# Weighted sums three ticks behind the scores, six probability buffers, and forget sums and query transposes moved inside a projection group

## The chip, the cores and the metric

The kernel runs on the eight NeuronCores of one Trainium2 chip, each core on its own rows of the output. The metric is the time of one execution on the device in microseconds (us), that of the slowest core. TensorE (PE in the rows; PEld is its weight load) multiplies matrices into PSUM, ScalarE (ACT) and VectorE (DVE) read PSUM and write SBUF, GpSimd (POOL) and SyncE (SP) start most of the DMAs. Every engine works through its own queue in order, and the engines wait for one another through semaphores.

## The reference, cut to what matters

```python
h = rmsnorm(x, norm_g); proj = h @ w_in            # x: 8192 x 2048, w_in: 2048 x 6664
logf = log_sigmoid(f_logit + b_f)                  # 8 heads
cT   = cumsum(logf)                                # over the sequence
s    = einsum('bqhd,bkhd->bhqk', q_block, k) * 128**-0.5
s    = where(k_pos <= q_pos, s + c[q] - c[k], -inf)
y_fox = einsum('bhqk,bkhd->bqhd', softmax(s), v) * silu(fox_gate)
y = concat([y_conv, y_fox, y_mem]); out = rmsnorm(x + y @ w_out, final_g)
```

There are a gated convolution group (`y_conv`), an attention with forget gates over eight heads of 128 (`y_fox`) and a cross attention into 256 memory tokens (`y_mem`). The change concerns `y_fox` alone.

## The kernel before

Core c owns the query tiles c, c+8, ..., c+56 of 128 rows (NJ = 8). A first part of about 440 us makes the queries, the gates, the convolution group and the memory group of these 1024 rows. The second part, about 1310 us, is the one that the change touches. Every core makes all keys and values itself, in 16 blocks of 512 rows (NCH = 16).

**Stages.** Stage n, from 0 to 16, does two things at once on TensorE. It projects block n: twelve groups V(i,cg) (four row tiles by three column pieces of 384, 384 and 264), then eight groups K(h), one per head. And it runs the attention of block c = n-1. Stage 16 has the output projection in place of V and K: 32 groups W(j,ncg) of 512 columns, four for each of the eight query tiles. Each group is 16 matmuls in eight parts of two, into one of two PSUM banks `pm`, which the groups use in turn: `GI` gives each group its number gi, its bank is gi % 2, and its first matmul waits until `s_ev` says that all groups up to gi-2 are evacuated by VectorE.

**Ticks.** The attention of a block is cut into ticks (h, p, kt): head, piece of the query tiles, key tile. There are 64 ticks in a block while more than four query tiles are live (n up to 8), else 32. A tick has scores S (one matmul of 128 times w columns into one of two banks `pS`), the exponential P on ScalarE (two instructions where p = 0, the diagonal piece, else one), for p = 0 the mask on VectorE (line 1171), and w weighted sums PV (129 columns each, line 986) into `pO`. After four ticks VectorE adds `pO` to `O` (lines 1152, 1160). In slot T(u) TensorE issues S of tick u and PV of tick u-2. S of tick t waits for the exponential of tick t-2 (`s_ex`), PV for its own exponential and mask (`s_ex`, `s_mk`), the exponential of tick t for PV of tick t-4, whose buffer of four it takes (`s_pv`).

**Order.** `slots_of(n)` writes one list of slots per stage, by hand; every engine walks the same list and does its share of each slot. Between the parts of the projection it spreads the T slots evenly by column counts, and among them stand:

- SQ: ScalarE squares a piece of 1024 columns of x for the row norms (line 251), 8 a stage, waiting for its load.
- Z: after the last part of K(1), two fp32 matmuls over the 64 log forget gates give running sums and totals (lines 960, 961); VectorE copies them (1114) and makes the biases of the next stage's exponentials in 11 small instructions (1117 to 1135).
- YR, YD, Y: in odd stages from 3 to 15, and once in stage 16, a query tile is finished: divided and gated on VectorE (1195, 1203), then, after the last part of V(3,0) (in stage 16 of W(6,1)), transposed by eight matmuls (1015) and copied over its queries in `qT` (1209).

Z and Y have group numbers of their own, so they take a bank in turn like a group does, and their copies count in `s_ev`.

Of the kernel before, what the change touches and what calls it, by code (L numbers as in the profile page):

```python
# [17 lines left out]
NJ = 8  # L18
# [7 lines left out]
NCH = 16  # L26
GW = 256
# [53 lines left out]
def slots_of(n):  # L81

    proj = []
    if n < NCH:
        for i in range(4):
            for cg in range(3):
                proj += [(2 * VG[cg][1], ("V", i, cg, part)) for part in range(8)]
        for h in range(H):
            proj += [(2 * 512, ("K", h, part)) for part in range(8)]
    if n == NCH:  # L90
        for j in range(NJ):
            for ncg in range(4):
                proj += [(2 * 512, ("W", j, ncg, part)) for part in range(8)]
    total = sum(cost for cost, _ in proj)
    if n == NCH:
        total = total * 55 // 100
    nt = len(ticks_of(n - 1)) + 3 if 1 <= n <= NCH else 0
    out = []
    u = 0
    done = 0  # L100
    for cost, slot in proj:
        while u < nt and (u + 0.5) * total <= done * nt:
            out.append(("T", u))
            u += 1
        out.append(slot)
        done += cost
        if slot[0] == "W":
            _, j, ncg, part = slot
            if (j, ncg, part) == (4, 3, 7):
                out.append(("YR", NJ - 1))  # L110
            if j == 5 and part in (3, 7):
                out.append(("YD", NJ - 1, 2 * ncg + part // 7))
            if (j, ncg, part) == (6, 1, 7):
                out.append(("Y", NJ - 1))
            if j >= 1 and (ncg, part) == (0, 5):
                out.append(("FN", j - 1))
        elif slot[0] == "V":
            _, i, cg, part = slot
            if part == 7 and cg in (0, 2) and n + 1 < NCH:
                out.append(("SQ", 8 * (n + 1) + 2 * i + cg // 2))  # L120
            if n >= 3 and n % 2 == 1:
                g = (n - 3) // 2
                if (i, cg, part) == (0, 0, 5):
                    out.append(("YR", g))
                if part == 3 and 1 <= 3 * i + cg <= 8:
                    out.append(("YD", g, 3 * i + cg - 1))
                if (i, cg, part) == (3, 0, 7):
                    out.append(("Y", g))
        else:
            _, h, part = slot  # L130
            if (h, part) == (0, 3):
                out.append(("LC",))
            if (h, part) == (1, 7):
                out.append(("Z",))
            if (h, part) == (3, 7):
                out.append(("FA",))
            if (h, part) == (4, 7) and n + 1 < NCH:
                out.append(("RS", n + 1))
    while u < nt:
        out.append(("T", u))  # L140
        u += 1
    if n == NCH:
        out.append(("FN", NJ - 1))
    return out
# [6 lines left out]

GI = {}
for _n in range(NCH + 1):
    for _s in SLOTS[_n]:
        if _s[0] == "V" and _s[3] == 7:
            GI[("V", _n, _s[1], _s[2])] = len(GI)
        elif _s[0] == "K" and _s[2] == 7:
            GI[("K", _n, _s[1])] = len(GI)
        elif _s[0] == "Z":
            GI[("Z", _n)] = len(GI)  # L160
        elif _s[0] == "Y":
            GI[("Y", _s[1])] = len(GI)
        elif _s[0] == "W" and _s[3] == 7:
            GI[("W", _s[1], _s[2])] = len(GI)

# [12 lines left out]
def build_nc():  # L178
# [32 lines left out]
    with es:  # L211
# [584 lines left out]
        with p4:  # L796
# [3 lines left out]
            P = [at(f"P_{i}", [128, 512], BF16, A_P + 1024 * i) for i in range(4)]  # L800
# [53 lines left out]
            s_yr, s_y = sem("s_yr"), sem("s_y")  # L854
# [67 lines left out]
            def p4_tensor(e):  # L922
                for n in range(NCH + 1):
                    x_, c = xT[n % 2], n - 1
                    for slot in SLOTS[n]:
                        if slot[0] == "V":
# [3 lines left out]
                            if part == 0:  # L930
                                if i == 0 and cg == 0:
                                    e.wait_ge(d_xT[n % 2], 32 * (n // 2 + 1))
                                    if n == 0:
                                        e.wait_ge(s_fdP, 16)
                                        e.wait_ge(s_wf, 1)
                                if gi >= 2:
                                    e.wait_ge(s_ev, gi - 1)
                            for k in (2 * part, 2 * part + 1):
                                inst = e.matmul(out=pm[gi % 2][:, 0:w], lhsT=x_[:, k, i * 128:(i + 1) * 128], rhs=wv[:, k, c0:c0 + w],  # L939
                                                start=(k == 0), stop=(k == 15))  # L940
                            if part == 7:
                                inst.then_inc(s_mm, 1)
                        elif slot[0] == "K":
                            _, h, part = slot
                            gi = GI[("K", n, h)]
                            if part == 0:
                                e.wait_ge(s_ev, gi - 1)
                                if n == 0 and h == 0:
                                    e.wait_ge(s_fdA, 8)
                                    e.wait_ge(s_fdP, 24)  # L950
# [5 lines left out]
                        elif slot[0] == "Z":  # L956
                            gi = GI[("Z", n)]
# [4 lines left out]
                                     start=True, stop=True).then_inc(s_mm, 1)  # L962
                        elif slot[0] == "T":
# [11 lines left out]
                            if 0 <= u - 2 < len(TICKS[c]):  # L975
                                h, p, kt = TICKS[c][u - 2]
                                j0, w = pieces_of(c)[p]
                                t = TB[c] + u - 2
                                e.wait_ge(s_ex, t + 1)
                                if p == 0:  # L980
                                    e.wait_ge(s_mk, diag_no(c, u - 2) + 1)
                                if kt == 0 and t // 4 >= 2:
                                    e.wait_ge(s_rs, t // 4 - 1)
                                for s in range(w):
                                    bk, c0 = oslot(w, s)
                                    inst = e.matmul(out=pO[t // 4 % 2][:, bk, c0:c0 + 129], lhsT=P[t % 4][:, s * 128:(s + 1) * 128],  # L986
                                                    rhs=V[c % 2][:, kt, h, :], start=(kt == 0 and c0 == 0), stop=(kt == 3),
                                                    skip_group_check=True)
                                inst.then_inc(s_pv, 1)
                        elif slot[0] == "W":  # L990
                            _, j, ncg, part = slot
                            gi = GI[("W", j, ncg)]
                            if part == 0:
                                e.wait_ge(s_ev, gi - 1)
                                if ncg == 0 and j == 0:
                                    e.wait_ge(d_y5, 32)
                                    e.wait_ge(d_wo, 16 * 7)
                                    e.wait_ge(d_wo6, 16)
                                if ncg == 0 and j == NJ - 1:
                                    e.wait_ge(s_ev, GI[("Y", j)] + 1)  # L1000
# [7 lines left out]
                        elif slot[0] == "Y":  # L1008
                            g = slot[1]
                            gi = GI[("Y", g)]  # L1010
# [5 lines left out]
                            inst.then_inc(s_mm, 1)  # L1016

            def p4_scalar(e):
# [7 lines left out]
                for n in range(NCH + 1):  # L1026
                    c = n - 1
                    for slot in SLOTS[n]:
# [27 lines left out]
                        elif slot[0] == "T" and slot[1] < len(TICKS[c]):  # L1056
# [7 lines left out]
                            if t >= 4:  # L1064
                                e.wait_ge(s_pv, t - 3)
                            r_ = rstd4[:, c, kt:kt + 1]
                            if p == 0:
                                inst = e.activation(out=P[t % 4][:, 0:128], in_=pS[t % 2][:, 0:128], func=AF.Exp, bias=bdg[c % 2][:, kt, h:h + 1], scale=r_)  # L1068
                                if w > 1:
                                    inst.then_inc(s_exd, 1)  # L1070
                                    inst = e.activation(out=P[t % 4][:, 128:128 * w], in_=pS[t % 2][:, 128:128 * w], func=AF.Exp,  # L1071
                                                        bias=bnd[c % 2][:, kt, h:h + 1], scale=r_)
                            else:
                                inst = e.activation(out=P[t % 4][:, 0:128 * w], in_=pS[t % 2][:, 0:128 * w], func=AF.Exp,  # L1074
# [3 lines left out]
            def p4_vector(e):  # L1078
# [7 lines left out]
                for n in range(NCH + 1):  # L1086
                    c = n - 1
                    for slot in SLOTS[n]:
# [22 lines left out]
                        elif slot[0] == "Z":  # L1111
                            gi = GI[("Z", n)]
                            e.wait_ge(s_mm, gi + 1)
                            e.tensor_copy(out=zs[:].rearrange("p a i h -> p (a i h)"), in_=pm[gi % 2][:, 0:64]).then_inc(s_ev, 1)  # L1114
                            cum, tot = zs[:, 0], zs[:, 1]
                            e.wait_ge(s_ev, gi + 1)
# [22 lines left out]
                        elif slot[0] == "T":  # L1139
                            u = slot[1]  # L1140
                            if 0 <= u - 3 < len(TICKS[c]) and TICKS[c][u - 3][2] == 3:
                                h, p, kt = TICKS[c][u - 3]
                                j0, w = pieces_of(c)[p]
                                t = TB[c] + u - 3
                                po = pO[t // 4 % 2]
                                if u - 3 == 3:
# [15 lines left out]
                            if 0 <= u - 1 < len(TICKS[c]) and TICKS[c][u - 1][1] == 0:  # L1162
# [7 lines left out]
                                p_ = P[t % 4][:, 0:128]  # L1170
# [25 lines left out]
                        elif slot[0] == "YD":  # L1196
                            _, g, h = slot
                            if h == 0:
                                e.wait_ge(d_gt, 16 * (g + 1))
                                e.wait_ge(s_yr, g + 1)  # L1200
                                if g >= 1:
                                    e.wait_ge(s_mm, GI[("Y", g - 1)] + 1)
                            e.scalar_tensor_tensor(out=yb[:, h, :], in0=O[:, g, h, 0:128], scalar=yrec[:, h:h + 1], in1=gt[:, h, :],
                                                   op0=ALU.mult, op1=ALU.mult).then_inc(s_y, 1)
                        elif slot[0] == "Y":
                            g = slot[1]
                            gi = GI[("Y", g)]
                            e.wait_ge(s_mm, gi + 1)
                            e.tensor_copy(out=qT[:, :, g * 128:(g + 1) * 128],
                                          in_=pm[gi % 2][:].bitcast(BF16).rearrange("p (h t) -> p h t", t=128)).then_inc(s_ev, 1)  # L1210
# [61 lines left out]
```

## Time and profile before

| | |
|---|---|
| median of 3 runs | 1784.27 us (1780.07 to 1978.37) |
| profiled execution | 1779.47 us |
| its span on the slowest core (7) | 1777.9 us |
| spans of the eight cores | 1759.5 to 1777.9 us |
| TensorE busy, share of the span | 91% |
| ScalarE, VectorE busy | 51%, 43% |

The profiled execution's own time is its span and 1.6 us around it. Idle time of TensorE in the rows is counted from the modelled end of the matmul before, which lies some time after the moment at which the next one could have started.

### The profile page before, as it was taken

To read this page: it belongs to the slowest core of one execution; us is meant where nothing else is said; L and a number is where in the kernel's file an instruction comes from. 1 tells how busy PE (TensorE), PEld (TensorE's weight loads), DVE (VectorE), ACT (ScalarE), POOL (GpSimd) and SP (SyncE) were. 2 spreads that over 40 slices of the span, in tenths; PEclk is the share of its full clock that TensorE was granted. 3 is DMA by queue.
4 is the path that set the end of the run, shared out by engine and by line. 5 is a ranking of instruction groups with operands and counts; after the bars stand their busy time and mean duration, and the time that the engine had idled before them with its cause. 6 is when DMAs were issued, how large, how long until landed. Compare 5 with 4: busy or idle time off the path is not lost.

```text
span 1777.9 us, 32898 instructions; the slowest of 8 cores (1759.5 to 1777.9 us)
## 1 busy us (share of the span) xinstructions
PE 1622.7 (91%) x10992; PEld 976.4 (55%) x10992; DVE 755.6 (43%) x1809; ACT 909.6 (51%) x1832; POOL 97.2 (5%) x125
## 2 busy tenths in 40 slices
PE   1798799976499999999999999999999999999998
PEld 1454587433356565665656565665655656555443
DVE  3416993944124333433433343333334334334443
ACT  3520123434227777777777686765655645442332
POOL 0012300001300000000000000000000000001000
PEclk9999699998699999999999999999999999999999
DMA  9666946534823223231415052341523523726532
GB/s 249 190 114 143 203 84 131 131 71 124 231 45 104 57 88 71 79 84 61 108 43 124 21 149 42 103 106 44 143 53 97 132 51 110 139 52 153 166 140 105
DMA packets 51855, 192.96 MB, mean 109 GB/s; under 512 B 8048, under 2 KB 12784, under 8 KB 44144
## 3 DMA queue, kind: packets, MB, share of 16 engines
q0 software_dynamic: 13792, 65.54, 21.4%
q1 hardware_dynamic: 33456, 121.12, 20.9%
q10 hardware_dynamic: 4448, 4.19, 0.7%
q8 instruction: 98, 1.61, 0.4%
q14 instruction: 61, 0.50, 0.1%
HBM read 243.79 MB, written 12.58 MB: 144 GB/s over the span
## 4 chain that ended last, share of the span: by engine, by line
PE 83%; DMA 7%; DVE 3%; issue 3%; ACT 2%; POOL 1%; DVEq 0%; SPq 0%; ACTq 0%; POOLq 0%
PE pm L952 24%; PE pm L939 24%; PE pmm L591 8%; PE pO L986 7%; PE pS L973 7%; PE pm L1004 6%; PE pmm L585 5%; DMA wb<-w_pack 2%; DMA xp<-x_all 2%; DMA xb<-x_own 2%; DMA xp<-w_in 1%; PE pmm L594 1%; DMA gscr<-gfs 1%; DVE acc L703 1%; ACT hb L606 1%
## 5 line engine op out<-in xcount | busy, mean ns | idle before, releaser
L939 PE MATMUL pm<-wv,xT 128*128 128x384 bf16 (+1 forms) x3072 | 515.7, 310 | 33.4 <-DVE V L1104 33.4
L952 PE MATMUL pm<-xT,wk 128*128 128x512 bf16 x2048 | 506.1, 380 | 6.4 <-DVE zs L1114 6.1
L1068 ACT ACTIVATE P<-pS,bdg,rstd 128x128 bf16<-128x128 f32 x512 | 235.2, 459 | 317.4 <-PE pS L973 208.9
L939 PEld LDWEIGHTS pm<-wv,xT 128*128 128x128 bf16 x3072 | 286.5, 98 | 149.6 <-issue 35.3
L952 PEld LDWEIGHTS pm<-xT,wk 128*128 128x128 bf16 x2048 | 184.3, 98 | 158.7 <-issue 9.9
L986 PE MATMUL pO<-V,P 128*128 128x129 bf16 x2304 | 256.8, 221 | 12.9 <-DVE P L1171 12.6
L1071 ACT ACTIVATE P<-pS,bnd,rstd 128x384 bf16<-128x384 f32 (+2 forms) x448 | 265.7, 593 | 0.0
L986 PEld LDWEIGHTS pO<-V,P 128*128 128x128 bf16 x2304 | 188.5, 98 | 135.2 <-issue 24.1
L973 PE MATMUL pS<-qT,KT 128*128 128x384 bf16 (+3 forms) x768 | 250.3, 326 | 6.1 <-ACT P L1071 5.9
L1074 ACT ACTIVATE P<-pS,bnd,rstd 128x384 bf16<-128x384 f32 (+2 forms) x256 | 170.5, 676 | 88.7 <-PE pS L973 73.3
L1110 DVE CAST KT<-pm 128x512 bf16<-128x512 f32 x128 | 88.5, 692 | 266.3 <-PE pm L952 266.3
L1104 DVE TENSOR_SCALAR V<-pm,rstd 128x384 bf16<-128x384 f32 (+1 forms) x192 | 109.8, 572 | 212.3 <-PE pm L939 178.3
L591 PE MATMUL pmm<-hTo,wb 128*128 128x512 bf16 x768 | 174.8, 385 | 11.3 <-DVE hTo L728 9.0
L1171 DVE TENSOR_TENSOR P<-P,dmask 128x128 bf16<-128x128 bf16 x512 | 109.0, 221 | 176.1 <-ACT P L1068 174.7
L703 DVE SCALAR_TENSOR_TENSOR acc<-uext,convw,acc 128x1024 f32<-128x1024 f32 x120 | 164.5, 1371 | 10.4 <-DVE uext L776 0.2
L251 ACT ACTIVATE xp<-xp 128x1024 f32<-128x1024 f32 x128 | 135.3, 1057 | 35.6 <-DMA xp<-x_all 35.3
L591 PEld LDWEIGHTS pmm<-hTo,wb 128*128 128x128 bf16 x768 | 75.3, 99 | 101.0 <-issue 18.2
L973 PEld LDWEIGHTS pS<-qT,KT 128*128 128x128 bf16 x768 | 75.7, 99 | 73.7 <-issue 12.1
L1160 DVE SCALAR_TENSOR_TENSOR O<-O,fac,pO 128x387 f32<-128x387 f32 (+2 forms) x176 | 94.8, 539 | 0.9 <-PE pO L986 0.8
L585 PE MATMUL pmm<-wb,hTo 128*128 128x256 bf16 x768 | 86.7, 278 | 3.5 <-DMA wb<-w_pack 3.5
L585 PEld LDWEIGHTS pmm<-wb,hTo 128*128 128x128 bf16 x768 | 76.4, 100 | 13.7 <-issue 3.7
L907 POOL DMA_DIRECT2D xT<-x_t x30 | 15.9, 536 | 1039.3 <-PE pm L952 1039.3
(131 smaller groups left out, 926.2 us busy)
## 6 DMA issues: line engine op xcount, KB each, us to landing
xp<-x_all SPq DMA_DIRECT2D x128, 512.0 KB, 4.7
xT<-x_t POOLq DMA_DIRECT2D x32, 1024.0 KB, 15.9
wb<-w_pack POOLq DMA_DIRECT2D x44, 512.0 KB, 8.4
xp<-w_in SPq DMA_DIRECT2D x32, 512.0 KB, 6.6
xb<-x_own SPq DMA_DIRECT2D x8, 1024.0 KB, 14.9
xo<-x_own SPq DMA_DIRECT2D x8, 1024.0 KB, 6.3
out<-obuf SPq DMA_DIRECT2D x16, 512.0 KB, 2.6
wv<-w_out POOLq DMA_DIRECT2D x8, 512.0 KB, 19.4
```

Of the source, the lines that this page charges most:

```text
L251: e.activation(out=xp[it % 3][:], in_=xp[it % 3][:], func=AF.Square, accum_out=ssq[:, t // 4 % 2, 2 * (t % 4) + half:2 * (t % 4) + half + ...
L585: inst = e.matmul(out=pm_[:, 0:GW], lhsT=hTo[:, k, t * 128:(t + 1) * 128], rhs=w_[:, k, :], start=(k == 0), stop=(k == 15))
L591: inst = e.matmul(out=pm_[:], lhsT=w_[:, k, t * 128:(t + 1) * 128], rhs=hTo[:, k, qc * 512:(qc + 1) * 512], start=(k == 0), stop=(k == 15))
L703: cv.inc(e.scalar_tensor_tensor(out=a_ct, in0=uext[:, ct, :, 2 + k:130 + k], scalar=convw[:, ct, k:k + 1], in1=a_ct, op0=ALU.mult, op1=ALU ...
L939: inst = e.matmul(out=pm[gi % 2][:, 0:w], lhsT=x_[:, k, i * 128:(i + 1) * 128], rhs=wv[:, k, c0:c0 + w], start=(k == 0), stop=(k == 15))
L952: inst = e.matmul(out=pm[gi % 2][:], lhsT=wk[:, k, h * 128:(h + 1) * 128], rhs=x_[:, k, :], start=(k == 0), stop=(k == 15))
L973: e.matmul(out=pS[t % 2][:, 0:128 * w], lhsT=KT[c % 2][:, h, kt * 128:(kt + 1) * 128], rhs=qT[:, h, j0 * 128:(j0 + w) * 128], start=True, ...
L986: inst = e.matmul(out=pO[t // 4 % 2][:, bk, c0:c0 + 129], lhsT=P[t % 4][:, s * 128:(s + 1) * 128], rhs=V[c % 2][:, kt, h, :], start=(kt == ...
L1068: inst = e.activation(out=P[t % 4][:, 0:128], in_=pS[t % 2][:, 0:128], func=AF.Exp, bias=bdg[c % 2][:, kt, h:h + 1], scale=r_)
L1071: inst = e.activation(out=P[t % 4][:, 128:128 * w], in_=pS[t % 2][:, 128:128 * w], func=AF.Exp, bias=bnd[c % 2][:, kt, h:h + 1], scale=r_)
L1074: inst = e.activation(out=P[t % 4][:, 0:128 * w], in_=pS[t % 2][:, 0:128 * w], func=AF.Exp, bias=bnd[c % 2][:, kt, h:h + 1], scale=r_)
L1104: e.tensor_scalar_mul(out=V[n % 2][:, i, 3 * cg:3 * cg + nh, 0:128], in0=pm[gi % 2][:, 0:nh * 128].rearrange("p (h d) -> p h d", d=128), s ...
```

## The change

1. `LAG = 3`: PV of tick u-3, not u-2, stands in slot T(u), and the addition of `pO` to `O` moves one slot too (u-4 for u-3). The mask stays at u-1. A stage has one T slot more, so all T slots of a stage lie a little differently among its parts.
2. `NPB = 6`: six probability buffers of 512 columns for four; the exponential of tick t waits for PV of tick t-6. The two new ones lie in SBUF behind the small tiles.
3. Z moves from the end of K(1) to the middle (after part 3) of K(2), and Y from the end of V(3,0) to its middle, in stage 16 from the end of W(6,1) to its middle. Both lose their group numbers: they use the bank that the group around them doesn't, and have semaphores of their own (`s_zm`, `s_zev`, `s_ytr`, `s_yev`). The next group in that bank, K(3), V(3,1) or W(6,2), waits for the copy besides `s_ev`.

```diff
+LAG = 3
+NPB = 6
...
-    nt = len(ticks_of(n - 1)) + 3 if 1 <= n <= NCH else 0
+    nt = len(ticks_of(n - 1)) + LAG + 1 if 1 <= n <= NCH else 0
...
-            if (j, ncg, part) == (6, 1, 7):
+            if (j, ncg, part) == (6, 1, 3):
                 out.append(("Y", NJ - 1))
...
-                if (i, cg, part) == (3, 0, 7):
+                if (i, cg, part) == (3, 0, 3):
                     out.append(("Y", g))
...
-            if (h, part) == (1, 7):
+            if (h, part) == (2, 3):
                 out.append(("Z",))
...
-        elif _s[0] == "Z":
-            GI[("Z", _n)] = len(GI)
-        elif _s[0] == "Y":
-            GI[("Y", _s[1])] = len(GI)
...
+def ybank(g):
+
+    return (GI[("V", 2 * g + 3, 3, 0)] if g < NJ - 1 else GI[("W", 6, 1)]) + 1
...
+                                if (i, cg) == (3, 1) and n >= 3 and n % 2 == 1:
+                                    e.wait_ge(s_yev, (n - 3) // 2 + 1)
...
+                                if h == 3:
+                                    e.wait_ge(s_zev, n + 1)
...
-                            gi = GI[("Z", n)]
+                            gi = GI[("K", n, 2)] + 1
                             e.wait_ge(s_ev, gi - 1)
                             e.wait_ge(s_l, 2 * n + 2)
...
-                            if 0 <= u - 2 < len(TICKS[c]):
-                                h, p, kt = TICKS[c][u - 2]
+                            if 0 <= u - LAG < len(TICKS[c]):
+                                h, p, kt = TICKS[c][u - LAG]
...
-                                if ncg == 0 and j == NJ - 1:
-                                    e.wait_ge(s_ev, GI[("Y", j)] + 1)
+                                if (j, ncg) == (6, 2):
+                                    e.wait_ge(s_yev, NJ)
...
-                            if t >= 4:
-                                e.wait_ge(s_pv, t - 3)
+                            if t >= NPB:
+                                e.wait_ge(s_pv, t - NPB + 1)
...
-                                if u - 3 == 3:
+                                if u - LAG - 1 == 3:
                                     e.wait_ge(s_fac, c + 1)
```

TensorE at Z in stage 3, before. The names: `pm` projection, `pS` scores, `pO` weighted sums, `lc` log forget gates; numbers behind a name tell its buffer. The first row is the last half of K(1), and K(2) begins at the row that waits for `s_ev`.

```order
L952 MATMUL pm_1<-xT_1_56,wk_1_53 128x512 x4
L960 MATMUL pm_0<-lc_1_126,uinc_1_44 128x32 [waits s_ev,s_l]
L961 MATMUL pm_0<-lc_1_126,onesf_1_45 128x32
L973 MATMUL pS_1<-qT_1_52,KT_0_110 128x512 [waits s_ex]
L986 MATMUL pO_1<-V_0_112,P_3_118 128x129 [waits s_ex]
L986 MATMUL pO_1<-V_0_112,P_3_118 128x129 x2
L952 MATMUL pm_1<-xT_1_56,wk_1_53 128x512 [waits s_ev]
L952 MATMUL pm_1<-xT_1_56,wk_1_53 128x512 x3
L973 MATMUL pS_0<-qT_1_52,KT_0_110 128x512 [waits s_ex]
L986 MATMUL pO_0<-V_0_112,P_0_115 128x129 [waits s_ex,s_mk,s_rs]
```

TensorE at the same place, after: Z stands between two halves of K(2).

```order
L960 MATMUL pm_0<-xT_1_56,wk_1_53 128x512 x4
L968 MATMUL pm_1<-lc_1_128,uinc_1_44 128x32 [waits s_ev,s_l]
L969 MATMUL pm_1<-lc_1_128,onesf_1_45 128x32
L981 MATMUL pS_0<-qT_1_52,KT_0_110 128x384 [waits s_ex]
L994 MATMUL pO_0<-V_0_112,P_1_116 128x129 [waits s_ex,s_mk]
L994 MATMUL pO_0<-V_0_112,P_1_116 128x129 x3
L960 MATMUL pm_0<-xT_1_56,wk_1_53 128x512 x4
```

What moved: before, K(1)'s last half in `pm_1`, Z in `pm_0` and K(2) in `pm_1` again stand one behind the other. Now Z goes to `pm_1`, the bank of K(1), while K(2) fills `pm_0`, and half a group lies between Z and K(3).

VectorE at the same place, before: the evacuation of K(1), the copy of Z and the first of its small instructions.

```order
L1160 SCALAR_TENSOR_TENSOR O_1_114<-O_1_114,fac_0_132,pO_0 128x3x129
L1110 CAST KT_1_111<-pm_1 128x512 [waits s_mm]
L1114 COPY zs_1_127<-pm_0 128x64 [waits s_mm]
L1117 COPY suf_1_128<-zs_1_127 128x8 [waits s_ev]
L1118 TENSOR_TENSOR tmpx_1_129<-zs_1_127,nsel_1_50 128x32
```

VectorE, after, from the evacuation of K(1) to the copy of Z.

```order
L1118 CAST KT_1_111<-pm_1 128x512 [waits s_mm]
L1179 TENSOR_TENSOR P_1_116<-P_1_116,dmask_1_46 128x128 [waits s_exd]
L1168 SCALAR_TENSOR_TENSOR O_1_114<-O_1_114,fac_0_134,pO_1 128x3x129 [waits s_pv]
L1179 TENSOR_TENSOR P_2_117<-P_2_117,dmask_1_46 128x128 [waits s_exd]
L1122 COPY zs_1_129<-pm_1 128x64 [waits s_zm]
L1125 COPY suf_1_130<-zs_1_129 128x8 [waits s_zev]
```

What moved: two masks and an addition to `O` now stand between the evacuation of K(1) and Z. In both, the 11 small instructions follow the copy without a mask among them, and a mask follows them.

TensorE at Y in stage 16, before, from the last part of W(6,1) on: `yb` is the gated tile.

```order
L1004 MATMUL pm_0<-wv_1_54,ym5_1_144 128x512 x4
L1015 MATMUL pm_1<-ident_1_43,yb_1_120 128x128 [waits s_ev,s_y]
L1015 MATMUL pm_1<-ident_1_43,yb_1_120 128x128 x7
L1004 MATMUL pm_0<-O_1_114,yc5_1_143 128x512 [waits s_ev]
L1004 MATMUL pm_0<-O_1_114,yc5_1_143 128x512 x3
```

TensorE, after, from the middle of W(6,1) on.

```order
L1012 MATMUL pm_1<-wo7_1_141,qT_1_52 128x512
L1023 MATMUL pm_0<-ident_1_43,yb_1_122 128x128 [waits s_ev,s_y]
L1023 MATMUL pm_0<-ident_1_43,yb_1_122 128x128 x7
L1012 MATMUL pm_1<-wv_1_54,qT_1_52 128x512 x4
L1012 MATMUL pm_1<-wv_1_54,ym5_1_146 128x512 x4
L1012 MATMUL pm_0<-O_1_114,yc5_1_145 128x512 [waits s_ev,s_yev]
```

What moved: the transposes take `pm_0`, the bank of W(6,0), eight matmuls earlier than they did, and W(6,2) waits for their copy.

## Rows read from the trace of the kernel before

**Rows 1.** The page: the span, and the chain that ended last by engine.

```profile
span 1777.9 us, 32898 instructions; the slowest of 8 cores (1759.5 to 1777.9 us)
...
PE 83%; DMA 7%; DVE 3%; issue 3%; ACT 2%; POOL 1%; DVEq 0%; SPq 0%; ACTq 0%; POOLq 0%
```

**Rows 2.** Cores: span and granted clock, the shortest and the longest core.

```profile
core 3: 1759.5 us, clock 0.980
...
core 7: 1777.9 us, clock 0.973
```

**Rows 3.** Windows of core 7, columns in the first line.

```profile
core 7: us, PE busy (x) PEld busy (x) DVE busy (x) ACT busy (x) POOL busy (x), PEclk, DMA share, GB/s
880.00:920.00 40.00, 38.16 (x294) 24.19 (x291) 17.21 (x57) 29.72 (x60) 0.00 (x0) 1.00 0.24 74
...
1520.00:1560.00 40.00, 34.13 (x244) 22.57 (x243) 12.51 (x42) 21.46 (x50) 4.12 (x8) 0.96 0.96 180
```

**Rows 4.** Waits of TensorE, core 7, 490 to 1778 us: sum, times, longest.

```profile
PE pO L986 <- DVE P L1171: 12.6, 16, 1.5
PE pm L952 <- DVE zs L1114: 6.1, 14, 0.6
PE pS L973 <- ACT P L1071: 5.9, 2, 3.1
PE pm L939 <- DVE V L1104: 3.0, 7, 0.4
PE pm L1004 <- DVE xo L1179: 0.5, 1, 0.5
```

**Rows 5.** Timeline at Z of stage 3: start, duration, instruction, idle before it.

```profile
742.75 0.33 PE L973 MATMUL pS<-qT,KT 128*128 128x384 bf16 x1
...
743.94 0.38 PE L973 MATMUL pS<-qT,KT 128*128 128x512 bf16 x1
...
744.33 1.03 PE L952 MATMUL pm<-xT,wk 128*128 128x512 bf16 x4
...
745.46 0.69 DVE L1110 CAST KT<-pm 128x512 bf16<-128x512 f32 x1 [3.41 <-PE pm L952]
...
746.07 0.21 DVE L1114 COPY zs<-pm 128x64 f32<-128x64 f32 x1
...
746.30 1.02 PE L952 MATMUL pm<-xT,wk 128*128 128x512 bf16 x4 [0.19 <-DVE zs L1114]
...
748.17 0.23 DVE L1171 TENSOR_TENSOR P<-P,dmask 128x128 bf16<-128x128 bf16 x1
...
748.65 0.39 PE L986 MATMUL pO<-V,P 128*128 128x129 bf16 x4 [1.12 <-DVE P L1171]
```

**Rows 6.** Timeline at Y of stage 15.

```profile
1616.18 0.61 PE L1015 MATMUL pm<-ident,yb 128*128 128x128 bf16 x8
1616.45 0.62 DVE L1104 TENSOR_SCALAR V<-pm,rstd 128x384 bf16<-128x384 f32 x1 [1.29 <-PE pm L939]
...
1617.22 1.46 PE L939 MATMUL pm<-wv,xT 128*128 128x384 bf16 x8 [0.43 <-DVE V L1104]
```

**Rows 7.** Timeline of stage 16 around W(6,1) and Y.

```profile
1743.69 2.48 DVE L1190 SCALAR_TENSOR_TENSOR obuf<-xo,sso,fgrep 128x1024 f32<-128x1024 f32 x2 [0.79 <-ACT sso L1055]
1744.31 1.03 PE L1004 MATMUL pm<-O,yc 128*128 128x512 bf16 x4
...
1746.04 1.03 PE L1004 MATMUL pm<-wv,qT 128*128 128x512 bf16 x4
1746.09 0.68 DVE L1179 TENSOR_TENSOR xo<-pm,xo 128x512 f32<-128x512 f32 x1
...
1748.87 1.02 PE L1004 MATMUL pm<-O,yc 128*128 128x512 bf16 x4 [0.50 <-DVE xo L1179]
```

**Rows 8.** The page's costliest groups: the squares, busy, mean ns, idle before.

```profile
L251 ACT ACTIVATE xp<-xp 128x1024 f32<-128x1024 f32 x128 | 135.3, 1057 | 35.6 <-DMA xp<-x_all 35.3
```

**Rows 9.** Timeline: TensorE's wait for ScalarE at 1545 us.

```profile
1544.98 0.27 PE L973 MATMUL pS<-qT,KT 128*128 128x256 bf16 x1 [3.08 <-ACT P L1071]
```

More of the change, by code:

```diff
@@ L799, in build_nc @@
             O = at("O_1", [128, NJ, H, 129], F32, A_O)
-            P = [at(f"P_{i}", [128, 512], BF16, A_P + 1024 * i) for i in range(4)]
+            P = [at(f"P_{i}", [128, 512], BF16, A_P + 1024 * i if i < 4 else A_SM + 2112 + 1024 * (i - 4)) for i in range(NPB)]
             gt = at("gt_1", [128, H, 128], BF16, A_GT)
@@ L961, in p4_tensor @@
                             e.matmul(out=pm[gi % 2][:, 32:64], lhsT=ones_f[:], rhs=lc[:].rearrange("p i h -> p (i h)"),
-                                     start=True, stop=True).then_inc(s_mm, 1)
+                                     start=True, stop=True).then_inc(s_zm, 1)
                         elif slot[0] == "T":
@@ L985, in p4_tensor @@
                                     bk, c0 = oslot(w, s)
-                                    inst = e.matmul(out=pO[t // 4 % 2][:, bk, c0:c0 + 129], lhsT=P[t % 4][:, s * 128:(s + 1) * 128],
+                                    inst = e.matmul(out=pO[t // 4 % 2][:, bk, c0:c0 + 129], lhsT=P[t % NPB][:, s * 128:(s + 1) * 128],
                                                     rhs=V[c % 2][:, kt, h, :], start=(kt == 0 and c0 == 0), stop=(kt == 3),
@@ L1009, in p4_tensor @@
                             g = slot[1]
-                            gi = GI[("Y", g)]
+                            gi = ybank(g)
                             e.wait_ge(s_ev, gi - 1)
@@ L1111, in p4_vector @@
                         elif slot[0] == "Z":
-                            gi = GI[("Z", n)]
-                            e.wait_ge(s_mm, gi + 1)
-                            e.tensor_copy(out=zs[:].rearrange("p a i h -> p (a i h)"), in_=pm[gi % 2][:, 0:64]).then_inc(s_ev, 1)
+                            gi = GI[("K", n, 2)] + 1
+                            e.wait_ge(s_zm, n + 1)
+                            e.tensor_copy(out=zs[:].rearrange("p a i h -> p (a i h)"), in_=pm[gi % 2][:, 0:64]).then_inc(s_zev, 1)
                             cum, tot = zs[:, 0], zs[:, 1]
-                            e.wait_ge(s_ev, gi + 1)
+                            e.wait_ge(s_zev, n + 1)
                             zv.inc(e.tensor_copy(out=suf[:, 3, :], in_=tot[:, 3, :]))
@@ L1140, in p4_vector @@
                             u = slot[1]
-                            if 0 <= u - 3 < len(TICKS[c]) and TICKS[c][u - 3][2] == 3:
-                                h, p, kt = TICKS[c][u - 3]
+                            if 0 <= u - LAG - 1 < len(TICKS[c]) and TICKS[c][u - LAG - 1][2] == 3:
+                                h, p, kt = TICKS[c][u - LAG - 1]
                                 j0, w = pieces_of(c)[p]
-                                t = TB[c] + u - 3
+                                t = TB[c] + u - LAG - 1
                                 po = pO[t // 4 % 2]
-                                if u - 3 == 3:
+                                if u - LAG - 1 == 3:
                                     e.wait_ge(s_fac, c + 1)
```

24 lines of the change are left out of this document (12 added, 12 removed).

## The prediction, made before the changed kernel had run

> **What bounds the kernel now.** I read the page's chain first: TensorE carries 83% of the chain that ended last [rows 1]. The DMA share of it belongs to the first part of the program, which the change leaves alone. The windows then say how full TensorE is in the second part: 38.16 of 40 us at 880 to 920, at a granted clock of 1.00, the 2.4 GHz level [rows 3]. ScalarE is busy for 29.72 us of the same 40 and VectorE for 17.21, so neither is the bound on average; they can only hold TensorE up at single places. So the change can win what TensorE idles in the second part, and lose what new waits bring there. The waits of TensorE list that idle time: five kinds, 12.6 + 6.1 + 5.9 + 3.0 + 0.5 = 28.1 us [rows 4]. In the lists of cores 0, 3 and 5 the first, fourth and fifth sum are the same to the tenth and the second is 5.5 or 6.1; only the wait for ScalarE differs. The spans differ by 18.4 us [rows 2], so the waits that the change aims at don't make the difference between cores, and a gain should come to all of them alike.
>
> **A wait costs more than its row says.** The idle time in a row begins at the modelled end of the matmul before. One matmul of 512 columns lasts 0.38 us, four in a row 1.03 us, so they start (1.03 - 0.38) / 3 = 0.217 us apart [rows 5], and the next could have started 0.38 - 0.217 = 0.163 us ahead of that end. Each wait of [rows 4] therefore cost about 0.16 us more than is shown. That is an estimate from those two rows; I take it for all kinds.
>
> **Waits for the mask (PV at line 986, 12.6 us in 16).** Stage 3 shows how the long ones arise. VectorE evacuates K(1) from 745.46, copies Z at 746.07, makes its small instructions, and only at 748.17 masks the tick whose PV TensorE wants to issue; PV starts at 748.65 after 1.12 us of idle time [rows 5]. Two things change here. PV gets one more tick, and a tick is 743.94 - 742.75 = 1.19 us long [rows 5]. And the evacuation of K(1), 746.07 - 745.46 = 0.61 us, no longer stands directly ahead of Z. The longest such wait is 1.5 us [rows 4], with the hidden part 1.66 us, against 1.19 + 0.61 = 1.80 us. So I expect all 16 to go: 12.6 + 16 x 0.163 = 15.2 us. The bounds are that the shift to three ticks alone works (the longest keeps 1.66 - 1.19 = 0.47 us; 16 like it would be 7.5 us that stay) and that all goes. I take all, since 1.80 is above 1.66. The waits of ScalarE for a buffer are no term: it has slack wherever TensorE is the bound.
>
> **Waits at Z (line 952, 6.1 us in 14).** Before, Z's two matmuls are short, so K(2) asks at once for the bank that K(1) just filled, and waits for its evacuation: 0.19 us at 746.30 in stage 3 [rows 5], up to 0.6 us elsewhere [rows 4]. After, Z takes the bank of K(1) half a group later, and K(3) asks for it another half group, eight matmuls or 8 x 0.217 = 1.7 us, after Z. The copy needs 746.30 - 746.07 = 0.23 us [rows 5] once VectorE comes to it, and the longest thing that can stand before it is one addition to `O`. I expect no wait: 6.1 + 14 x 0.163 = 8.4 us won. Z's own matmuls cost the same wherever they stand.
>
> **Waits at Y (line 939, 3.0 us in 7).** The same pattern: at 1616.45 VectorE begins to evacuate V(3,0), and V(3,1) starts only at 1617.22 after 0.43 us [rows 6]. After, the transposes stand four parts earlier, in the bank of V(2,2). V(3,1) waits for their copy (0.68 us on VectorE); the eight matmuls between them take 8 x (1.46 - 0.30) / 7 = 1.3 us [rows 6] (0.30 us being about what one lasts), so it hides, though with 0.5 us to spare it is the tightest place of the seven stages. Won: 3.0 + 7 x 0.163 = 4.1 us.
>
> **Y in stage 16 (line 1004, 0.5 us once).** W(6,2) loses its wait of 0.50 us [rows 7] and 0.16 us. But here the new place has a price. Y wants the bank of W(6,0) after four parts of W(6,1), that is at 1746.04, when the fifth part starts in this trace; VectorE is still at the two long instructions of the row norm until 1746.09 and then evacuates W(6,0) for 0.68 us [rows 7]. TensorE waits there in order, with the rest of W(6,1) behind: 1746.77 - 1746.04 = 0.7 us, about 0.8 with the semaphore. So this term is 0.66 - 0.8 = -0.1 us.
>
> **Waits for ScalarE (line 973, 5.9 us in 2).** S of tick t waits for the exponential of tick t-2, before and after: there are still two `pS` banks. One of the two waits is the 3.08 us at 1544.98 [rows 9], in the window in which the DMA engines are 0.96 busy [rows 3]: ScalarE stands at a square whose piece of x is late. Neither the lag nor the buffers touch that. I count 0, with bounds of 6.2 us won (ticks and loads happen to fall apart) and the same again lost.
>
> **The squares against the shifted ticks.** Each of 112 squares in stages 1 to 14 takes 1.057 us of ScalarE [rows 8]. The ticks around them move by up to one part, 2 x 0.166 = 0.33 us [rows 6]. Today no wait is shown that isn't the late load's. If the backlog after a square now reached S of the second tick behind it, it could cost up to 0.33 us each, 37 us in all; the nearest row, today's list [rows 4], says 0. ScalarE has a quarter of its time free [rows 3] and each stage only has a few squares close before a tick. I take 1 us.
>
> **Sum.** 15.2 + 8.4 + 4.1 - 0.1 - 1 = 26.6 us. The profiled execution's own time is 1779.47 us, which gives 1752.9 us. Of the three runs shown, the median, 1784.27 us, and the lowest, 1780.07 us, lie 4.8 and 0.6 us above the profiled one; the third is far off and not used. I add the mean of the two, 2.7 us: 1755.6, say **1755 us**, 1.6% under the median. A change of this kernel can be told from none at about 2%.
>
> **The clock, a rule against the row.** In the window with waits of 1.17 us and less the granted clock is 1.00 [rows 3], and the one window shown below that, 0.96, holds the late loads, which stay; so I count nothing for the clock. The Trainium skill (TensorE: Matmul & The Clock Gate, "A second HAM failure mode: psum-queue depth-cycling") says that small idle times of TensorE between groups of matmuls can themselves send its clock down and up again. By that rule the change would give back clock too; the row leaves room for at most 0.04 x 40 = 1.6 us in that window, and the sum would be 28.2 us in place of 26.6.
>
> **The rivals.**
> First, ScalarE takes over part. TensorE runs closer to it, and at the squares S waits for the exponential of two ticks ago. For it: the ScalarE queue is full to three quarters with 1.057 us lumps in it. Against it: no such wait is shown now. At 0.1 us per square, 11 us come back: about 1766 us.
> Second, the waits move and nothing is won: each engine arrives earlier at a later place where it waits as long. For it: VectorE does the same work, and its block of Z is as long as before. Against it: TensorE's time between the waits is gapless, and the masks gain a whole tick. 1782 us.
> Third, the other side, slower. The same mechanism as the first at its full price: a square now lies a part closer ahead of a tick's exponential, and each of the 112 costs up to 0.33 us. It decides from 27.6 / 112 = 0.25 us per square on; at 0.33 us it gives 1782 + 37 - 28 = 1791 us. For it: all squares stand behind the last part of a group, and the list puts a T slot right behind more of them than before. Against it: [rows 4], and it would need nearly every square.
> Fourth, more is won: the two waits at the late loads go as well and the base is the lower run. The other terms without the new waits are 15.2 + 8.4 + 4.1 + 0.7 = 28.4 us: 1780.07 - 28.4 - 6.2 = 1745 us.
> That the change doesn't do what it says I rule out from the order of instructions: the moves are there.
>
> **How the numbers follow.** Forecast as above 0.70; part given back 0.13; nothing won 0.06; slower than before 0.04; more won 0.07. The range of 8 in 10 takes the forecast with its bounds (up to half of the 7.5 us of mask waits stay, 2.7 us of uncertainty in the base either way, the late loads up to 6 us either way) and most of the first rival: 1747 to 1770 us. Below 2% from 1784.27 lies 1748.6 us: the forecast reaches that only when the base is the lower run and the fourth case helps, 0.07. Slower by over 2% (1820 us) needs more than any case gives: 0.01. Within 2%: 0.92.
>
> **What the profile after would show.** TensorE's waits for the mask at the weighted sums, for Z's copy at the key groups and for the evacuation at the value groups: each gone, or under 1 us together. One new wait of about 0.8 us, less the hidden 0.16, ahead of the transposes in stage 16. The waits for ScalarE at S still there, few and near 1545 us. TensorE's busy time nearly as before, its span some 26 us shorter, on every core. I am wrong in the mask term if PV still waits for VectorE after Z; in the term of the squares if S waits in many places for exponentials with a square just ahead; and in the whole account if the waits go and the span does not shrink, which would mean that the gaps were not on the path.

## The result: 1756.9 us, 1.3% less

The changed kernel takes 1756.88 us (median of 4 runs, 1756.14 to 1757.67); its ratio to the kernel before is 0.9871, 95% interval 0.9856 to 0.9885. Predicted were 1755 us, within 1747 to 1770. All ratios here, and the median of 1780.07 us that is used below for the kernel before, are of undisturbed runs alone, since some runs of most versions fall into a state in which a die is slower. The profiled execution took 1756.14 us. A gain of 1.3% is below the 2% that the prediction names, but the interval excludes 1, and the finer measure below shows it on every core.

The page's span and chain (of core 1, now the slowest), to set beside [rows 1], and a window of core 7, to set beside [rows 3]:

```profile
span 1754.6 us, 32919 instructions; the slowest of 8 cores (1738.7 to 1754.6 us)
...
PE 83%; DMA 8%; ACT 2%; DVE 2%; issue 2%; POOL 1%; SPq 0%; DVEq 0%; ACTq 0%; POOLq 0%
```
```profile
880.00:920.00 40.00, 39.96 (x295) 24.12 (x294) 16.60 (x55) 29.91 (x63) 0.00 (x0) 1.00 0.15 47
```

The window that showed 38.16 us of TensorE before now shows 39.96; VectorE and ScalarE are about as busy there as they were (16.60 and 29.91 us for 17.21 and 29.72). The waits of TensorE on core 7 from 490 us on (sum, times, longest) answer to [rows 4]:

```profile
PE pS L981 <- ACT P L1079: 5.8, 8, 2.0
PE pm L1012 <- DMA wv<-w_out: 1.3, 1, 1.3
PE pm L1023 <- DVE xo L1187: 0.8, 1, 0.8
PE pO L994 <- DVE P L1179: 0.4, 2, 0.2
PE pS L981 <- ACT P L1076: 0.2, 1, 0.2
```

Of 12.6 us for the mask 0.4 is left; the waits for `zs` and for the evacuation of V are off the list. Three things are new. One is a wait of 0.8 us ahead of the transposes of stage 16, as expected. One is 1.3 us for the load of the output weights, which TensorE now reaches earlier (cores 1 and 7 have it, the others don't). The third is among the nine waits for the exponential in the first and the last line: four of them stand at late loads of x, as before, and five of 0.16 to 0.18 us are new. At Z of stage 3 on core 1, which runs 3 us behind core 7 there (start, duration; compare [rows 5]):

```profile
744.36 1.03 PE L960 MATMUL pm<-xT,wk 128*128 128x512 bf16 x4
...
745.86 0.23 DVE L1122 COPY zs<-pm 128x64 f32<-128x64 f32 x1 [1.44 <-PE pm L969]
...
745.98 1.03 PE L960 MATMUL pm<-xT,wk 128*128 128x512 bf16 x4
...
747.98 0.22 DVE L1179 TENSOR_TENSOR P<-P,dmask 128x128 bf16<-128x128 bf16 x1
...
748.35 0.39 PE L994 MATMUL pO<-V,P 128*128 128x129 bf16 x4
```

VectorE is free when Z's sums come (it waited 1.44 us for them). Its block of small instructions still holds the mask up until 747.98, but PV at 748.35 starts without a wait. The transposes of stage 16, on core 1 too (compare [rows 7]), wait for the evacuation that ends 0.26 us before them:

```profile
1722.44 0.68 DVE L1187 TENSOR_TENSOR xo<-pm,xo 128x512 f32<-128x512 f32 x1
...
1723.38 0.61 PE L1023 MATMUL pm<-ident,yb 128*128 128x128 bf16 x8 [0.82 <-DVE xo L1187]
```

**A finer measure.** The first part of the program varies by several us between cores and runs. So I also take, per core, the time from the first matmul of K(0) in stage 0 to the last of the output projection, and its mean over eight cores, in the profiled execution of each version. Before it is 1274.3 us, after 1250.6 us: 23.7 us less, with single cores within 3.5 us of either mean, so that no core of the one comes near a core of the other. It agrees with 1780.07 - 1756.88 = 23.2 us and is called the second part below. It is one execution of each version, and the late loads of x differ in each, so a difference of 1 or 2 us of it may be chance.

### The profile page after: what moved, and what is told of

It reads as the page before. It is cut to its first block, busy times and chain, and to the rows that moved or that the text cites. A ratio compares the mean times of both kernels' runs of the same rounds, so it can differ in the third digit from the quotient of the medians.

```text
span 1754.6 us, 32919 instructions; the slowest of 8 cores (1738.7 to 1754.6 us)
## 1 busy us (share of the span) xinstructions
PE 1618.0 (92%) x10992; PEld 975.9 (56%) x10992; DVE 756.7 (43%) x1809; ACT 904.3 (52%) x1832; POOL 95.8 (5%) x125
## 4 chain that ended last, share of the span: by engine, by line
PE 83%; DMA 8%; ACT 2%; DVE 2%; issue 2%; POOL 1%; SPq 0%; DVEq 0%; ACTq 0%; POOLq 0%
PE pm L945 24%; PE pm L960 23%; PE pmm L595 8%; PE pO L994 7%; PE pS L981 7%; PE pm L1012 6%; PE pmm L589 5%; DMA wb<-w_pack 2%; DMA wv<-w_out 2%; DMA xb<-x_own 2%; DMA xp<-w_in 1%; DMA xp<-x_all 1%; PE pmm L598 1%; DMA gscr<-gfs 1%; DVE acc L707 1%
```

## The experiments

### The parts one by one

Lag 3 and six buffers alone, in the kernel before (all the edits of points 1 and 2 of the change, none of point 3; two of its lines are shown):

```diff
-                            if 0 <= u - 2 < len(TICKS[c]):
+                            if 0 <= u - LAG < len(TICKS[c]):
-    nt = len(ticks_of(n - 1)) + 3 if 1 <= n <= NCH else 0
+    nt = len(ticks_of(n - 1)) + 4 if 1 <= n <= NCH else 0
```

> The kernel before with lag 3 and six buffers alone; Z and Y stay at the ends of their groups. Theory A (the terms of the prediction add up): the mask waits of 15.2 us go, all but up to 0.47 us at the longest, 1 us comes back at the squares; 13 to 14 us less than before, ratio 0.992 to 0.993, and the waits at zs (6.1 us in 14) and V (3.0 us in 7) stay in the list. Theory B (lag and Z overlap: without the move of Z the small instructions still hold the mask up for longer than a tick): some 3 to 7 us of waits for the mask stay, 7 to 11 us less, ratio 0.994 to 0.996. Theory C (the lag only moves the waits to S, through ScalarE): the mask waits go and waits for the exponential of 5 us and more come, ratio above 0.996.

Measured: ratio 0.9921 (0.9901 to 0.9942), second part 14.9 us less. Its waits on core 7:

```profile
PE pS L975 <- ACT P L1073: 7.1, 8, 2.3
PE pm L954 <- DVE zs L1116: 3.7, 12, 0.6
PE pm L941 <- DVE V L1106: 1.7, 4, 0.4
```

No wait for the mask is left. It looks like theory A, but the waits at `zs` and V fell too (6.1 us in 14 and 3.0 us in 7 before), which the lag can't do. The shifted placement of the ticks is part of this run, and the next ones show that it matters.

Z alone, and Y alone, each with its own semaphores as in the change (the line that moves Z is shown; Y moves as in the change):

```diff
-            if (h, part) == (1, 7):
+            if (h, part) == (2, 3):
                 out.append(("Z",))
```

> The kernel before with Z moved into K(2), in the other bank, alone; lag 2, four buffers, Y as before. Theory A: 8.4 us less (ratio 0.995), the waits at zs gone, those for the mask as they were, 12.6 us in 16. Theory B (overlap): the evacuation of K(1) no longer stands ahead of Z on VectorE, so each of the eight mask waits above 1 us shrinks by up to 0.61 us as well: 10 to 13 us less, ratio 0.993 to 0.9945, mask waits 7 to 8 us. Rival: VectorE's block of Z now collides with a mask in the middle of K(2), the mask waits grow, ratio 0.997 or more.

> The kernel before with Y moved into V(3,0) and into the middle of W(6,1), in the other bank, alone. My sum: 4.1 us less from the seven waits at V, 0.1 us more in stage 16: 4 us less, ratio 0.9975 to 0.998, within the noise of the runs; the list should lose V (3.0 us in 7) and gain one wait of 0.8 us ahead of the transposes of stage 16. Rival (V(3,1) waits for the copy of the transposes instead): a new wait at that place in the seven stages and a ratio of 1.000.

Measured: Z 0.9920 (0.9905 to 0.9936), second part 11.0 us less; Y 0.9987 (0.9975 to 0.9998), 3.0 us less. The mask's wait with Z, then the same with Y and Y's new wait:

```profile
PE pO L988 <- DVE P L1173: 9.3, 16, 0.9
```
```profile
PE pO L993 <- DVE P L1178: 13.7, 19, 1.5
...
PE pm L1022 <- DVE xo L1186: 0.8, 1, 0.8
```

Z takes its own waits and 3.3 us of the mask's with it, and the longest of these falls from 1.5 to 0.9 us, about the 0.61 us of the evacuation. That is theory B, with less of the mask gone than it said (9.3 us are left, not 7 to 8). Y wins its seven waits and gives 1.1 us back to the mask.

The placement alone, one slot more and nothing else:

```diff
-    nt = len(ticks_of(n - 1)) + 3 if 1 <= n <= NCH else 0
+    nt = len(ticks_of(n - 1)) + 4 if 1 <= n <= NCH else 0
```

> The kernel before with one T slot more per stage and nothing else: lag 2, four buffers, but all ticks lie among the parts as they do in the changed kernel. It prices the squares against the shifted ticks by themselves. My term of 1 us: ratio 0.999 to 1.001, with a few waits of TensorE for the exponential that were not there. First rival of the prediction (ScalarE takes over at the squares, 0.1 us or more each): 11 us more, ratio 1.006. If the ratio is under 0.998, part of what the change wins comes from the placement and not from the lag.

Measured: 1.0037 (1.0025 to 1.0050), 6.8 us more, and not at the squares:

```profile
PE pO L988 <- DVE P L1173: 22.3, 18, 1.8
```

The mask's waits nearly double. In the list another slot now stands directly behind Z (in stage 3 T(42) in place of T(41)), so another mask comes behind its block. The waits at `zs` and V fall in the same run, from 6.1 to 3.2 us and from 3.0 to 1.7 us. The long mask waits also go with a lower clock. On core 0 a wait of 1.79 us ends at 832.85, and the window around it holds one of four dips of TensorE's granted clock in this run, the only ones in any run here from 530 us on that don't stand at a late load.

```profile
832.85 0.57 PE L988 MATMUL pO<-V,P 128*128 128x129 bf16 x4 [1.79 <-DVE P L1173]
```
```profile
820.00:860.00 40.00, 37.65 (x247) 20.97 (x251) 14.45 (x47) 25.72 (x51) 0.00 (x0) 0.96 0.05 15
```

Four of the eight cores (0, 2, 5 and 7) have one such dip each, 0.91 over 20 us or 0.09 x 20 = 1.8 us. Each begins within 0.3 us of the end of a mask wait, of 1.79 us on core 0 and of 1.59 us on the other three. Every core has six waits of 1.5 to 1.8 us at the same places, so 44 of 48 passed without a dip. So the lag has to be tried without this shift. Lag 3 and six buffers with the ticks spread as before, the extra slot at the end of the stage:

```diff
-        while u < nt and (u + 0.5) * total <= done * nt:
+        while u < nt and (u + 0.5) * total <= done * (nt - 1):
```

> The kernel before with lag 3 and six buffers, with its own placement of the ticks and its own Z and Y: the lag by itself, free of the shifted placement that the first run had. My mask term alone: 15.2 us less, ratio 0.9915, the waits for the mask gone or under 0.5 us each, those at zs (6.1 us in 14) and V (3.0 us in 7) as before. If the mask stays late by more than a tick behind Z, 3 us and more of mask waits stay and the ratio is 0.993 or more.

Measured: 0.9957 (0.9944 to 0.9969), second part 8.7 us less. Its waits for the mask, and stage 3 behind Z:

```profile
PE pO L988 <- DVE P L1173: 3.4, 8, 0.8
```
```profile
734.80 0.38 PE L975 MATMUL pS<-qT,KT 128*128 128x512 bf16 x1
...
735.18 0.59 PE L954 MATMUL pm<-xT,wk 128*128 128x512 bf16 x2
...
735.62 0.38 PE L975 MATMUL pS<-qT,KT 128*128 128x512 bf16 x1
...
735.82 0.36 DVE L1173 TENSOR_TENSOR P<-P,dmask 128x128 bf16<-128x128 bf16 x2
...
736.29 0.39 PE L988 MATMUL pO<-V,P 128*128 128x129 bf16 x4 [0.30 <-DVE P L1173]
```

The one more tick that PV gets here is a short one: the scores stand 735.62 - 734.80 = 0.82 us apart with one part between them, not 1.19 us with two. So a wait of 1.12 us turned into 0.30 us, and the longest kept 0.8 us. The lag alone wins a little over half of the mask term of 15.2 us.

Set beside the first run it shows what the shift does at lag 3 while Z and Y are in their old places: it wins 14.9 - 8.7 = 6.2 us. The lists of core 7 agree: without the shift the mask has 3.4 us in 8, `zs` 6.1 in 14 and V 3.0 in 7; with it they are none, 3.7 in 12 and 1.7 in 4. So the same shift costs in one kernel and wins in another.

### Lag, buffers and placement in the changed kernel

The changed kernel with lag 2 (and four buffers); with four buffers and lag 3; with the placement of before (the edit shown last). In all of them a stage keeps as many T slots as in the changed kernel, so that lag and buffers by themselves don't move the ticks:

```diff
-LAG = 3
+LAG = 2
```
```diff
-NPB = 6
+NPB = 4
```

> The changed kernel with lag 2 and four buffers: Z, Y and the placement as in the changed kernel. It tells what the lag is worth once Z is moved. If the terms add, it is slower than the changed kernel by the mask waits of this placement, 22.3 + 18 x 0.16 = 25 us: ratio 1.001. If the move of Z takes away part of the same waits (it took 3.3 us of 12.6 in the old placement), it is slower by about 15 to 20 us: ratio 0.995 to 0.998.

> The changed kernel with four probability buffers instead of six. With lag 3 the exponential of tick t then waits for the weighted sums of tick t-4, which TensorE issues in slot t-1, so one slot ahead of the scores that this exponential needs anyway. If that order is all that counts, the buffers are worth nothing: ratio to the kernel before 0.987, as with six. If ScalarE needs the room (it would have to be able to run ahead), waits of TensorE for the exponential come up, tenths of a microsecond at many ticks: ratio 0.990 or more.

> The changed kernel with its ticks spread among the parts as in the kernel before; the one T slot more comes at the end of each stage. The placement alone cost 6.8 us at lag 2, all of it in waits for the mask (22.3 us in place of 12.6). Theory A: at lag 3 no mask is late in either placement, so the placement is worth at most the four waits for the exponential behind a square (4 x 0.33 = 1.3 us): ratio 0.986 to 0.988. Theory B: the shifted placement also costs at lag 3, in waits too short to be shown: ratio 0.984 or less.

| the changed kernel with | ratio (95%) | second part against before |
|---|---|---|
| nothing else | 0.9871 (0.9856 to 0.9885) | -23.7 us |
| lag 2, four buffers | 0.9982 (0.9969 to 0.9996) | -3.3 us |
| four buffers | 0.9893 (0.9875 to 0.9912) | -21.8 us |
| the placement of before | 0.9857 (0.9831 to 0.9884) | -26.8 us |
| lag 4, the placement of before | 0.9869 (0.9849 to 0.9889) | -26.6 us |

Waits for the mask at lag 2, and the first waits at lag 3 with four buffers, on core 7:

```profile
PE pO L993 <- DVE P L1178: 20.2, 22, 1.3
```
```profile
PE pS L980 <- ACT P L1078: 5.1, 7, 2.2
...
PE pO L993 <- DVE P L1178: 0.4, 2, 0.2
```

Once Z and Y are moved in this placement, the lag is worth 20.4 us, all of it mask waits. That lies between the two cases on record, 25 us and 15 to 20 us. In the placement of before it would be about 26.8 - (11.0 + 3.0) = 12.8 us, if Z and Y add up there; no run has the two together at lag 2. The two more buffers don't show: the intervals overlap, 1.9 us of the second part is within its scatter, and the list is that of six buffers. With the placement of before, waits for the mask and behind squares are gone from the list; these are all, in the second part, on core 7:

```profile
PE pS L980 <- ACT P L1078: 4.1, 2, 3.5
PE pm L1022 <- DVE xo L1186: 0.8, 1, 0.8
```

So the shifted placement costs 3.1 us in the changed kernel by the second part; the whole times don't tell the two apart. Four of its waits are for the exponential right behind a square, as in stage 3 of the changed kernel (core 1):

```profile
695.28 1.05 ACT L255 ACTIVATE xp<-xp 128x1024 f32<-128x1024 f32 x1
...
696.66 0.68 ACT L1079 ACTIVATE P<-pS,bnd,rstd 128x384 bf16<-128x384 f32 x1
...
697.48 0.32 PE L981 MATMUL pS<-qT,KT 128*128 128x384 bf16 x1 [0.16 <-ACT P L1079]
```

Lag 4 was tried there too:

> The changed kernel with lag 4, six buffers, and the placement of the kernel before. The run with lag 3 in that placement shows no wait for the mask at all. If the mask is the only thing that the lag pays for, a fourth tick is worth nothing: ratio as with lag 3, 0.9857. If short waits of the weighted sums, under what the trace shows, are still there at lag 3, it is lower by 0.002 or more.

It wins nothing over lag 3 (26.6 against 26.8 us), which is the case on record in which the mask is all that the lag pays for.

### A version that beats both

The longest wait left, 29 to 34 us by core from about 435 us on, is no part of the change. First V's buffer and the row norm of block 0 early:

```diff
+                e.wait_ge(s_lv, 12)
+                e.memset(V[0][:], 1.0).then_inc(s_init, 1)
                 for k in range(1, 16, 2):
...
-                                    e.wait_ge(s_init, 3)
+                                    e.wait_ge(s_init, 1)
```

> Not about the change but about the longest wait left, 34 us of TensorE at 435 us for the first evacuation of V, which waits until GpSimd has set V and O to ones and zeros behind its scalings of the key weights. Here V's first buffer is set ahead of those scalings, the first evacuation waits for that one alone (the rest is waited for in stage 1), and the row norm of block 0 is made ahead of ScalarE's scalings. If nothing else is late at that place, some 30 us go: ratio 0.970. If the loads of the key weights come next (K(0) needs all sixteen scalings, done at 454.5 us in the trace of the changed kernel), V's groups end at about 457 us and little of it is given back. If the loads set the pace of the scalings and these are later than now, the ratio is 0.975 to 0.985.

Measured: 0.9802 (0.9783 to 0.9821). The wait is gone and another, of 16 to 22 us by core, has come in its place, on core 7:

```profile
484.52 1.06 ACT L254 ACTIVATE xp<-xp 128x1024 f32<-128x1024 f32 x1 [0.26 <-DMA xp<-x_all]
...
485.88 0.32 ACT L1050 ACTIVATE lc<-lce,cst 128x32 f32<-128x32 f32 x1
...
486.35 0.61 PE L974 MATMUL pm<-lc,uinc 128*128 128x32 f32 x2 [22.06 <-ACT lc L1050]
```

Z needs `lc`, and `lc` stands on ScalarE behind the eighth square, which waits for its load (the square before it had waited 7.20 us for its own). None of the three cases on record foresaw that; the measured ratio happens to fit the third. So in stage 0 the squares go behind the K groups and the row norm of block 1 behind them, with the early buffer and with the placement of before (two of the lines):

```diff
-            if part == 7 and cg in (0, 2) and n + 1 < NCH:
+            if part == 7 and cg in (0, 2) and 0 < n < NCH - 1:
...
+            if n == 0 and part == 7:
+                out.append(("SQ", 8 + h))
```

> The changed kernel with its ticks placed as in the kernel before, V's first buffer and the row norm of block 0 made early, and in stage 0 alone the eight squares moved behind the parts of K(0) to K(7), with the row norm of block 1 after them. That run with the early buffer took the 34 us wait away and 18 to 22 us of it came back as a wait of Z in stage 0: the logarithms of the gates stood on ScalarE behind squares that waited for their loads. If that is the whole of it, about 16 us more go, less 3 us for a row norm of block 1 that is late, and 3 us more from the placement: ratio 0.970 to 0.974. If the late loads of x hold up stage 1 instead (its first evacuation needs that row norm), 10 us or more come back there: ratio 0.977 or more.

Measured: 0.9700 (0.9681 to 0.9719), 1728 us, 3.0% less than before and 1.7% less than the changed kernel. The remaining waits on core 7, from 430 us on, are few. Core 7 is a quiet one: cores 0, 2, 4, 5 and 6 have waits at 482 to 512 us as well, the longest of 1.8 to 3.1 us, so the case on record in which loads hold up stage 1 came true in a small part.

```profile
PE pS L989 <- ACT P L1086: 2.0, 2, 1.6
PE pm L1031 <- DVE xo L1195: 0.8, 1, 0.8
```

## Why the prediction was right, and where its steps missed

The time fell in the range, and the account (the bound is TensorE, its small waits go) holds. Term by term:

- **The hidden part of a wait**, 0.163 us each, is borne out. On core 7 the listed idle time fell from 28.1 to 8.5 us, 19.6 us, and the second part by 24.6 us. The other 5.0 us over 40 - 13 = 27 fewer waits is 0.19 us each; on core 3 it is 0.13 us. The clock is in both: core 7 had a dip of about 1.8 us at a late load before and none after, core 3 the other way round. Over the eight cores the listed time fell by 19.3 us and the second part by 23.7 us, in 28.7 fewer waits, which is 0.15 us each.
- **The mask**: in the full change 12.2 of 12.6 us went, nearly all, as said. The reason given was partly wrong. The step "PV gets one more tick, and a tick is 1.19 us long" took the length from the wrong tick; the one behind Z is 0.82 us in stage 3. The bound "the longest keeps 0.47 us" failed with it: the lag alone leaves 0.8 us at the longest, without its hidden part, and 3.4 us in all. It takes lag and Z together: in the placement of before all of it wins 26.8 us, 4.1 us more than the lag (8.7) and Z and Y (11.0 + 3.0) add up to. By the lists of core 7, hidden parts counted and the late loads left out, it is 2.9 us more.
- **Z and Y**: 8.4 and 4.1 - 0.1 us were predicted. Alone they win 11.0 us (with 3.3 us of mask waits listed) and 3.0 us (1.1 us of mask waits came back). In the changed kernel both kinds of wait are off the list. Without the mask's part Z won 11.0 - 3.3 = 7.7 us and Y 3.0 + 1.1 = 4.1 us, so both terms are sized about right. The 0.8 us in stage 16 came as worked out.
- **The squares against the shifted ticks**, 1 us: this is the term of the sum that was mis-sized. The shift costs 3.1 us in the changed kernel. The four listed waits behind squares are 4 x (0.16 + 0.16) = 1.3 us of it, the mask waits left 0.7 us; the rest isn't resolved. In the kernel before it costs 6.8 us at lag 2, through the mask, and wins 6.2 us at lag 3, through the mask, `zs` and V. These are paths that the term didn't have: it only looked at ScalarE.
- **The waits for late loads of x**, taken as 0, stayed at 0.9 to 6 us a core before and after, 3.0 and 3.7 us on average. The wait for the output weights was missing from the prediction: 1.3 + 0.16 us on core 7, 1.1 + 0.16 us on core 1, none on the others.
- **The base**: 2.7 us was added for the runs above the profiled one. They came in 0.7 us above it. That and the smaller gain, 23.7 for 26.6 us, mostly cancel, so by luck 1755 is nearer to 1756.9 than its terms deserve.

The rivals fell: ScalarE gave back 1.3 us, not 11. For "nothing is won" the gaps would have had to be off the path. For the slower case each of 112 squares would have had to cost 0.25 us, and four cost 0.32. The fourth, more won, didn't come.

**The clock** gave nothing back, as the sum had it: outside the late loads it was 1.00 in every window of 20 us from 500 us on, before and after, on all cores; at the late loads the dip to 0.91 came on five cores before and on four after. But the row of one window was a thin ground for leaving the rule out. The section of the Trainium skill that the prediction cites (TensorE: Matmul & The Clock Gate, "A second HAM failure mode: psum-queue depth-cycling") says that short idle times of TensorE between groups of matmuls can send its clock down and up again. The run with the placement alone agrees in part: four of its 48 waits of 1.5 to 1.8 us came with a dip. The kernel before, whose longest mask wait is 1.5 us, and the changed one show none at a mask wait.

## What to carry to other kernels

Where one engine is the bound and its queue is written by hand, add up its small waits and the hidden part of each, here 0.16 us. Then undo them at their cause, a short group that takes its turn in the banks or a block of small instructions ahead of a mask. Slack given in ticks is worth the length of the ticks at the place where it is used, and one slot more shifts every tick, which by itself can cost or win as much as a part of the change; try the two apart, and in the kernel in which they shall stay. A wait of tens of microseconds at the start of a stage is worth more than all of that, but look first at what stands behind the same loads.

## What the runs showed of the hardware

A matmul of 128 x 512 that follows others starts 0.22 us after the one ahead, while the profile gives it 0.38 us. So idle time shorter than about 0.16 us doesn't show, and a longer one shows 0.16 us too short. I had not expected TensorE's clock to fall at a single wait between matmuls as short as 1.79 or 1.59 us, with matmuls close behind each other on both sides of it. On core 0 three matmuls of 512 columns behind the wait of 1.79 us took 1.49 us, where four take 1.03 us at 1.00. The other seven cores have the same wait at the same place and kept their clock there; why one core has the dip and another not stays open.

```profile
833.63 1.49 PE L954 MATMUL pm<-xT,wk 128*128 128x512 bf16 x3 [0.22 <-issue]
```
